# The first token tile is issued from ScalarE's queue instead of SyncE's

**Profile.** How to read it: one execution, slowest core, us unless ns; L and a number is a source line. 1 busy time by engine, 2 the same in 40 slices (tenths; PEclk the granted TensorE clock), 3 DMA queues, 4 the chain that set the end, 5 groups by cost and what they waited for, 6 DMA issues and landing times.

```text
span 268.6 us, 4201 instructions; the slowest of 8 cores (265.7 to 268.6 us)
## 1 busy us (share of the span) xinstructions
PE 260.4 (97%) x1654; PEld 227.3 (85%) x1654; DVE 184.5 (69%) x318; ACT 141.1 (53%) x224; POOL 30.7 (11%) x46
## 2 busy tenths in 40 slices
PE   8799999999999999999999999999999999999991
PEld 8688888899977777868889999889889988999980
DVE  1674534696899999985200459498786996878863
ACT  3764385726016566738620653491764357545733
POOL 1102410448080000030000030000000000000000
PEclk9999999999999999999999999999999999999998
DMA  5999999969401424208999479918999999993002
GB/s 102 319 238 271 305 338 307 332 194 329 130 13 68 156 78 156 60 21 259 294 343 344 172 234 341 307 62 247 319 329 309 328 328 346 316 320 134 2 0 78
DMA packets 19043, 59.29 MB, mean 221 GB/s; under 512 B 2000, under 2 KB 4432, under 8 KB 18384
## 3 DMA queue, kind: packets, MB, share of 16 engines
q1 hardware_dynamic: 18736, 58.75, 68.3%
q10 hardware_dynamic: 288, 0.27, 0.3%
HBM read 58.49 MB, written 0.52 MB: 220 GB/s over the span
## 4 chain that ended last, share of the span: by engine, by line
PE 95%; DMA 3%; ACT 1%; issue 0%; DVE 0%; SPq 0%; DVEq 0%; ACTq 0%
PE psum L571 39%; PE psum L577 16%; PE psum L809 15%; PE psum L641 7%; PE psum L778 6%; PE psum L699 3%; PE psum L738 3%; DMA x_raw<-in_xT 3%; PE psum L673 2%; PE psum L838 1%; PE psum L685 1%; PE psum L720 0%; PE psum L609 0%; PE psum L676 0%; PE psum L874 0%
## 5 line engine op out<-in xcount | busy, mean ns | idle before, releaser
L1297 DVE TENSOR_TENSOR val_lo<-val_raw,val_hi 128x1024 fp32r<-128x1024 f32 (+1 forms) x24 | 26.0, 1131 | 25.7 <-ACT val_hi L1062 25.7
L809 PE MATMUL psum<-x1g,gate_w 128*128 128x130 f32 x352 | 41.3, 275 | 0.0
L809 PEld LDWEIGHTS psum<-x1g,gate_w 128*128 128x128 f32 x352 | 40.6, 191 | 0.4
L571 PE MATMUL psum<-w_hi,x_hi 128*128 128x512 f32 x64 | 26.1, 408 | 0.0
L577 PE MATMUL psum<-x_hi,w_hi 128*128 128x512 f32 x64 | 24.6, 391 | 1.4 <-ACT x_hi L913 1.4
L571 PE MATMUL psum<-w_hi,x_lo 128*128 128x512 f32 x64 | 25.0, 391 | 0.0
L571 PE MATMUL psum<-w_lo,x_hi 128*128 128x512 f32 x64 | 25.0, 390 | 0.0
L577 PE MATMUL psum<-x_lo,w_hi 128*128 128x512 f32 x64 | 24.9, 389 | 0.0
L577 PE MATMUL psum<-x_hi,w_lo 128*128 128x512 f32 x64 | 24.9, 389 | 0.0
L1062 ACT ACTIVATE val_hi<-val_raw 128x1024 fp32r<-128x1024 f32 (+1 forms) x24 | 21.6, 976 | 0.0
L1271 DVE TENSOR_TENSOR_SCAN keep<-keep 128x1024 f32<-128x1024 f32 (+1 forms) x9 | 20.3, 2254 | 0.2 <-ACT keep L970 0.2
(11 more groups left out here) (176 smaller groups left out, 509.7 us busy)
## 6 DMA issues: line engine op xcount, KB each, us to landing
gate_w<-in_gate_w SPq DMA_DIRECT2D x22, 512.0 KB, 10.6
val_raw<-in_val_w SPq DMA_DIRECT2D x5, 2048.0 KB, 14.4
own_w<-in_own_w SPq DMA_DIRECT2D x10, 512.0 KB, 14.3
down_raw_a<-in_down_w SPq DMA_DIRECT2D x10, 512.0 KB, 6.2
down_raw_b<-in_down_w SPq DMA_DIRECT2D x10, 512.0 KB, 7.7
x_raw<-in_xT SPq DMA_DIRECT2D x16, 256.0 KB, 8.4
wk_raw<-in_wk SPq DMA_DIRECT2D x8, 256.0 KB, 8.5
xn_a<-in_xn SPq DMA_DIRECT2D x4, 512.0 KB, 8.1
```

The source lines that it names most:

```text
L571: ins = mm(dst, lhs[a], rhs[b], start=(first and n == 0), stop=(last and n == 2), **check)
L809: ins = mm(bank[4 + m % 2][:, i * 256:i * 256 + EXT], gate_w[:, (f + i) % TT, k, :], x1g[:, k, :], start=(k == 0 and i == 0), stop=(k == K ...
L1297: tt(val_lo[:, k, 0:n], val_raw[:, g % 2, k, 0:n], val_hi[:, k, 0:n].bitcast(F32), ALU.subtract).then_inc(s["val_low"], 1)
```

**Timings so far.**

| what | value |
|---|---|
| time, median of 3 runs | 271.64 us (270.4 to 271.84) |
| the profiled execution's own time | 270.75 us |
| span of the profiled core (core 3, the slowest) | 268.6 us |
| spans of the 8 cores | 265.7 to 268.6 us |
| granted TensorE clock of the cores | 0.994 to 0.999 of full speed |
| TensorE matmul busy | 260.4 us, 97% of the span |
| VectorE, ScalarE, GpSimd busy | 184.5, 141.1, 30.7 us |
| chain that ended last, by engine | PE 95%, DMA 3%, ACT 1% |
| HBM traffic | 220 GB/s over the span |

**Task.**

```python
h = rmsnorm(x, norm1_g[l])
proj = h @ w_in[l]
c_a, c_g, p_in, q, k, v = jnp.split(proj, split_at, axis=-1)
y_conv = conformer_conv(c_a, c_g, ...)
y_pool = multiscale_pool(p_in, pool_w[l], pool_scale[l])
y_attn = stick_breaking_attention(heads(q), heads(k), heads(v))
...
x = x + mix @ w_out[l]
h2 = rmsnorm(x, norm2_g[l])
val, gate = jnp.split(h2 @ ffn_up[l], 2, axis=-1)
gate = jax.nn.gelu(causal_dwconv(gate, ...), approximate=False)
x = x + (val * gate) @ ffn_down[l]
return rmsnorm(x, final_g)
```

**Modification.** SyncE's loop skips x tile 0, and ScalarE's program issues it right behind `gains`, into the same slot and with the same semaphore. Everything else keeps its order. The tile is waited for as before.

```diff
             def load_x(n):
 
+                if n == 0:
+                    return
                 h, k = divmod(n, KT)
                 at = X_POS[n]
                 if at >= X_SLOTS:
...
             act.dma_start(gains[:], io["gains"]).then_inc(dma["gains"][0], 16)
+            act.dma_start(x_raw[:, 0, :], io["xT"][0][:, 0:BANK]).then_inc(dma["x"][0], 16)
             act.wait_ge(s["ones_set"], 1)
             warm_up(ACT.Sqrt)
             act.wait_ge(dma["gains"][0], 16)
```

**Effect.** New time over old: 1.0042, so close to no change.

| | before | changed |
|---|---|---|
| median of all executions, side by side on the same chip | 270.21 us (22) | 271.94 us (22) |
| ratio of the executions compared, 95% interval | 1 | 1.0042, 1.0022 to 1.0063 |
| executions of 271.4 us or more, of the 20 compared | 6 | 16 |

The time is outside the predicted range of 269.2 to 271.7 us, and it moved the other way. The comparison leaves out two executions of each kernel that a slower die disturbed (287.91 and 292.63 us for the changed one). The three executions of before that were known ahead of the change (median 271.64 us) held two of the six long ones; the kernel's usual time is 270.2 us. Both kernels have two groups of times, near 270.2 and near 271.9 us, and the change moves executions from the first to the second.

A forecast was written before the change was run, and what follows sets the result against it. The prediction took the kernel, where the change acts, as bound by the first x tile's landing. An earlier start on core 3 gains 8.82 - 7.1 = 1.7 us, less a little, giving 270.2 us, range 269.2 to 271.7.

The forecast's parts named there:

- If the tile lands by about 6 us: First x tile, issued at about 1.15 us from ScalarE's queue: landing by then, core 3 starts at its warm-up's end, 7.1 us.
- every later load of SyncE starts sooner: SyncE's queue: one issue fewer, so every later x and key-weight load starts about 0.43 us sooner.
- A microsecond taken off the start comes off the span: TensorE, first matmul to end: 259.8 us on cores 5 and 3 alike, so later loads don't hold it back.
- 1.7 us of gain from the worst start, 8.82 us: Core 3, the slowest: TensorE's first real matmul moves from 8.82 to 7.1 us, its warm-up's end.
- the other cores' warm-ups end sooner: Cores other than core 3: their warm-ups end earlier, so they were not expected to limit the 1.7 us gain.
- The other side: Tile behind gains, sharing 16 DMA engines with SyncE's queue, lands a microsecond later than 8.02: 272.6 us; slower by over 0.5%: 0.08.

**Why the prediction was wrong.**

**Most of the slowdown is a clock drop, which the prediction didn't have.** The main cause is that TensorE idles longer, and on more cores, before its first real product, and that on one core or more the granted clock then falls to half (1.2 GHz) for about 3 us: there the products start 0.43 us apart instead of 0.23, and the core ends 1.5 us later (261.3 instead of 259.8 us from first product to end). The kernel's time is that of its slowest core. The slowest core shows the drop in 16 of 20 executions of the changed kernel. Without it the slowest span is 268.4 us, with it 269.95. Before, 6 of 20 executions took 271.6 us or more, as those with a drop do, and the slowest spans of the two kinds are 267.9 and 269.9 us. That gives 267.9 + 0.3 x 2.0 = 268.5 before and 268.4 + 0.8 x 1.55 = 269.6 after, a difference of 1.1 us or 0.42%, which is the measured one. Had the share of executions with a drop stayed at 0.3, the same sum would give 268.9 for the changed kernel; so by this estimate 0.8 of the 1.1 us comes with the drop. With 20 instead of 14 warm-up products the changed kernel took 270.48 us (ratio to before 1.0017) though its tile landed as late and TensorE started as late in the mean; with 9 instead of 14 the kernel before took 272.3 us (1.0061) though no load was moved, and its slowest core shows the drop in 6 of 10 executions. With 20 in both kernels the change costs 0.08 points instead of 0.42.

**"If the tile lands by about 6 us": this step failed first.** The prediction reasoned that the tile, no longer behind the first key weights, would be early on most cores. It was issued at 1.18 us, as before, and landed 5.9 us later in the mean of the cores, where it had taken 5.0. Only three of eight had it by 6.5 us, one of them by 6. The first key weights ahead of it weren't what it waited for. What counts is what shares the 16 DMA engines with it. On the core where it landed last, 0.88 MB of others had moved by then, against 0.78 MB before; on the core where it landed first, 0.69 MB against 0.53 MB. With SyncE held until it was there it took 4.1 us; with tile 8 in ScalarE's queue instead, it took 6.2 us even in its old place in SyncE's queue. Other traces of the same loads agree: 5.0, 4.6 and 4.8 us with the loads of before (14, 9 and 20 warm-up products), 5.9 and 5.75 us with those of the changed kernel (14 and 20). The prediction had seen that every later load of SyncE starts sooner, and took it for a gain. It is what the tile then has beside it: with a small spare load that kept SyncE's later transfers at their old times, the tile, still in ScalarE's queue, took 5.0 us again in the one execution profiled. The Trainium skill, in DMA: Bandwidth & Descriptors, section "Queues, rings and completion order", says that each DMA engine goes round robin between the queues that have work for it. The 5.9 and 6.2 us agree with that, but the 5.0 us with the spare load, also from two queues, shows that it isn't all. The Trainium skill, in Trainium Kernel Development and Optimization, section "Key Constraints", says that issuing from several engines saves only issue time, and here the tile gained not even that, as it was issued at 1.18 us from either queue; only SyncE's later loads went out sooner.

**"A microsecond taken off the start comes off the span" held, one way only.** The time from the first product to the end was 259.7 to 260.1 us on the seven cores of the changed kernel that kept the clock, and 259.7 to 259.9 before. It isn't a constant of the kernel: with half the clock it is 261.3 us. The trace of before couldn't show this, since none of its cores had dropped, though one had idled 1.6 us. But its measured times hinted at it: two of three stood at 271.64 and 271.84 us beside 270.4, and the profiled execution, at 270.75, didn't belong to the upper pair. The cores of those three weren't recorded; in the later runs of the kernel before every execution of 271.4 us or more had its slowest core at a mean clock of 0.992 or less. The prediction took 271.64 as the level and the profiled slowest core as its picture, and so subtracted a gain from a number that, by those later runs, held a drop which this trace did not contain.

**The sum named 1.7 us of gain from the worst start, 8.82 us.** In the changed kernel the worst start is 8.83. The worst core after was to start at the end of its warm-up; six of eight started after it, by 1.1 to 2.3 us. That is more cores with idle time than the four of before, and two of them idled 1.97 and 2.28 us, where none had idled over 1.57 us before; the drop was seen only from 1.97 us on. The step "the other cores' warm-ups end sooner" counted this as harmless, but when the tile is late on such a core, its early end makes the idle time longer.

**The other side was seen by its first half.** The prediction's strongest way to slower was that the tile, behind the gains and sharing the engines, lands later; it gave 272.6 us by a landing alone and 8% for any loss over 0.5%. The sharing was right. Where the clock held, the later landing costs about 0.5 us of slowest span (268.4 against 267.9 us, the first from four executions only); the rest comes with the clock. Its other half, the place behind the gains, isn't what costs: with the gains ahead of it and SyncE held, the tile landed after 3.3 us on four cores.

What stays open: why the drop takes one core and not another. In the changed kernel core 4 idled 2.28 us and kept its clock, and core 2 idled 1.97 and lost it. Over the eight profiles seven cores idled 1.97 us or more ahead of their first product, and six of them then ran at the slow pace; of the 57 that idled 1.75 us or less none lost it afterwards. The Trainium skill, in TensorE: Matmul & The Clock Gate, section "What's actually happening", says that the clock is gated by how busy the array has been, with the two levels 1.2 and 2.4 GHz, and that the moment isn't tied to the kernel's start. The levels agree with the 0.50 and 1.00 here, and so does the fact that the same kernel shows the drop in some executions only. Open is also how much of the later landing is the 0.46 us by which SyncE's transfers move up and how much the second queue: with SyncE's old times kept by a small spare load, the typical core was as early as before (median span 267.0 us), but the kernel took 272.34 us, with the drop on the slowest core in 6 of 8 executions.

**What to carry to other kernels.**

A transfer that everything waits for isn't made urgent by a queue of its own: it then shares the DMA engines with the queue that it left, and what stood behind it there goes out sooner and beside it. Here it landed 0.9 us later in the mean. Read the length of TensorE's idle time before a long stretch of products on every core, not on the slowest alone, and price it above its own length, because it can halve the clock of what follows. Where the times of a kernel fall into two groups, look up which of them the profile belongs to before taking anything off the median.

**What the runs showed of the hardware that wasn't expected.**

- A granted clock of 0.50 was seen after idle stretches of 1.97 us (changed kernel), 2.20 us (tile 8 in ScalarE's queue), and 2.29, 2.46 and 2.76 us (9 warm-up products). It fell when TensorE was at work again (0.86 in the stretch of 8 to 9 us, in which it resumed at 8.41), not while it idled. In the run with 9 warm-up products core 3 worked for over a microsecond at full clock before it fell:

```profile
8.00:9.00 1.00, 1.00 (x6) 0.79 (x5) 1.00 (x3) 0.73 (x2) 0.74 (x1) 1.00 1.00 195
9.00:10.00 1.00, 1.00 (x4) 0.79 (x3) 0.59 (x1) 0.53 (x1) 0.00 (x0) 0.53 1.05 389
```

- The clock column doesn't show every slow stretch. With 9 warm-up products, core 1 ran its first real products 0.43 us apart until 10.4 us, with the column at 1.00 (a pace of 0.23 us goes with 1.00 elsewhere):

```profile
9.00:10.00 1.00, 1.00 (x4) 0.71 (x3) 0.49 (x1) 0.20 (x1) 0.00 (x0) 1.00 0.96 363
```

  The pace of the products tells more than the column.

- The landing of the first large tiles has two kinds of cores. Before the change tile 0 took 3.7 to 3.9 us on cores 1, 2, 5 and 6, and 5.8 to 6.8 us on the others. On the slow kind all traffic pauses for about a microsecond between 4.2 and 5.5 us, on the quick kind it pauses only after the tile is in, from 5.0 to 5.8 us on. With SyncE held, and little else to move, the split was still there (3.3 us on four cores, 4.4 to 5.2 on four). Its cause is open.
